# First loads, first slots, last slot, and the engines of relu and squares, changed in an eight-core decoder layer

**Trace summary.** The page is one execution under the profiler, slowest core; times in us unless marked ns, Lnnn a source line. Parts: engine busy times, 40 slices in busy tenths (PEclk is TensorE's granted clock), DMA queues, the critical chain, the costliest instruction groups (busy, mean ns, idle before and its releaser), DMA issues.

```text
span 892.4 us, 17805 instructions; the slowest of 8 cores (873.1 to 892.4 us)
## 1 busy us (share of the span) xinstructions
PE 770.1 (86%) x6169; PEld 533.6 (60%) x6212; DVE 399.6 (45%) x723; ACT 359.5 (40%) x775; POOL 238.6 (27%) x206
## 2 busy tenths in 40 slices
PE   0564867988989998947999999999999999999995
PEld 0242544556465674734788887658577485684862
DVE  0051373455628447494862036224353362643611
ACT  2143555666656666733431144223323233141311
POOL 3100454153343534662655431011110110201101
PEclk9977997999999999978999999999999999999998
DMA  7998866448978668984699815002023041120201
GB/s 216 267 305 239 217 225 210 152 184 120 183 238 269 213 201 257 342 294 172 203 279 291 290 73 190 1 24 74 2 104 86 24 132 36 60 84 24 72 1 48
DMA packets 83477, 142.79 MB, mean 160 GB/s; under 512 B 7002, under 2 KB 50718, under 8 KB 82350
## 3 DMA queue, kind: packets, MB, share of 16 engines
q1 hardware_dynamic: 83390, 141.65, 52.0%
HBM read 120.17 MB, written 21.92 MB: 159 GB/s over the span
## 4 chain that ended last, share of the span: by engine, by line
PE 68%; DMA 10%; DVE 7%; issue 4%; SPq 4%; ACT 4%; POOL 1%; DVEq 0%; ACTq 0%; POOLq 0%
PE ps L587 23%; PE ps L687 18%; PE ps L305 8%; PE ps L659 6%; DMA stg<-w_ada 3%; DMA stg<-w_in 3%; PE ps L311 3%; PE ps L368 2%; PE ps L286 1%; SPq L1644 1%; DMA x1scr<-xq 1%; DMA xn<-x_p 1%; PE ps L380 1%; DVE mixT L1211 1%; DVE hn L1105 1%
## 5 line engine op out<-in xcount | busy, mean ns | idle before, releaser
L687 PE MATMUL ps<-wdn,fT 128*128 128x512 bf16 x750 | 165.6, 379 | 1.1 <-issue 0.2
L706 ACT ACTIVATE rl<-ps 128x512 f32<-128x512 f32 (+1 forms) x136 | 75.1, 553 | 133.1 <-PE ps L587 97.0
L687 PEld LDWEIGHTS ps<-wdn,fT 128*128 128x128 bf16 x768 | 75.1, 98 | 89.3 <-issue 0.2
L1478 POOL TENSOR_TENSOR stg<-stg,ftmp 128x1024 f32<-128x1024 f32 x15 | 35.7, 2383 | 332.6 <-DVE ftmp L1120 332.6
L587 PE MATMUL ps<-hT,wup 128*128 128x256 bf16 (+1 forms) x1024 | 117.6, 276 | 3.9 <-ACT rlE L706 1.6
L1342 DVE TENSOR_TENSOR fT<-rl 128x512 bf16<-128x512 f32 x104 | 86.1, 845 | 65.8 <-ACT rl L706 65.8
L587 PE MATMUL ps<-hTb,wup 128*128 128x256 bf16 x1024 | 113.5, 273 | 0.1
L587 PEld LDWEIGHTS ps<-hT,wup 128*128 128x128 bf16 x1024 | 99.7, 98 | 20.7 <-issue 4.9
L587 PEld LDWEIGHTS ps<-hTb,wup 128*128 128x128 bf16 x1024 | 100.0, 98 | 12.6 <-issue 0.2
L1120 DVE SCALAR_TENSOR_TENSOR ftmp<-ps,stat,GA 128x1024 f32<-128x1024 f32 x31 | 39.8, 1282 | 148.2 <-ACT stat L753 148.1
L305 PE MATMUL ps<-hT,w_in_t 128*128 128x256 bf16 x768 | 93.5, 284 | 12.1 <-ACT w_in_t L716 11.5
(11 more groups left out here) (248 smaller groups left out, 932.7 us busy)
## 6 DMA issues: line engine op xcount, KB each, us to landing
stg<-w_ada SPq DMA_DIRECT2D x24, 1024.0 KB, 10.3
stg<-w_up SPq DMA_DIRECT2D x16, 1024.0 KB, 8.5
stg<-w_down SPq DMA_DIRECT2D x16, 1024.0 KB, 8.8
stg<-w_in SPq DMA_DIRECT2D x10, 1024.0 KB, 15.2
xn<-x_p SPq DMA_DIRECT2D x16, 512.0 KB, 7.5
mub<-muscr SPq DMA_DIRECT2D x16, 512.0 KB, 5.9
xq<-x_p SPq DMA_DIRECT2D x16, 512.0 KB, 8.1
x1scr<-xq SPq DMA_DIRECT2D x16, 512.0 KB, 5.9
```

Source lines behind the costliest of these rows:

```text
L687: ins = e.matmul(pv[:, half * 512:(half + 1) * 512], lhsT=fT[0][:, k, j * 128:(j + 1) * 128], rhs=wdn[:, k, half * 512:(half + 1) * 512], ...
L706: e.activation(out=out, in_=src, func=func, **kws_).then_inc(*sig("act", "read", *group))
L1478: e.tensor_tensor(out=x, in0=x, in1=ftmp[:, j, :], op=ALU.add).then_inc(*sig("pool", "res", tag, i, j))
```

**Starting point.**

| What | Before |
|---|---|
| time, median of 3 | 891.91 us |
| profiled execution, its own time | 894.25 us |
| span in the profile, slowest core (core 2) | 892.4 us |
| spans of the eight cores | 873.1 to 892.4 us |
| mean granted TensorE clock, by core | 0.959 to 0.972 |
| TensorE busy | 770.1 us, 86% |
| VectorE / ScalarE / GpSimd busy | 399.6 / 359.5 / 238.6 us |

**Reference program.**

```python
mod = silu(c) @ w_ada + b_ada                    # adaLN: c (17 rows a core) x (1024, 6144)
sh1, sc1, ga1, sh2, sc2, ga2 = split(mod, 6)
hn = rmsnorm(x, g_pre1) * (1 + sc1) + sh1
z = hn @ w_in                                    # (1024, 2568): q, k, v, o, gates, u
h, C1, n1, m1 = mlstm(q, k, v, logf, ig, C0, n0, m0)   # 4 heads x 128, chunkwise, causal
h = rmsnorm(h, g_head) * sigmoid(o)
p_out = pool_mixer(u, windows=(2, 4, 8, 16))     # trailing means, then w_pool and pool_scale
x = x + ga1 * rmsnorm(concat(h, p_out) @ w_out, g_post1)
hn2 = rmsnorm(x, g_pre2) * (1 + sc2) + sh2
f = square(relu(hn2 @ w_up))                     # (1024, 4096)
x = x + ga2 * rmsnorm(f @ w_down, g_post2)       # w_down (4096, 1024)
```

**Change tried.** The diff, cut to its core. In words:

- SyncE issues six w_ada pieces and x(0) before the small transfers; x(1), x(2) and the two bounces are issued at other places among the w_in and w_out pieces.
- VectorE multiplies silu and copies it out before its other constants; the two constants of ScalarE and TensorE that silu needs get signals of their own.
- Modulation rows 2 and 3 are summed over their four pieces in one PSUM bank; before, each piece had a bank and VectorE added them. In slots 0 and 1 the pieces stand at other places.
- The first two w_out pieces are cast by ScalarE (before, by GpSimd), as are blocks 2 and 3 of w_up.
- relu moves from ScalarE to VectorE, and the square from VectorE to ScalarE, for all tiles of the MLP.
- The last slot has another order on all engines, with eight PSUM banks in place of seven; the first w_down pieces come in another order, with waits of their own.

```diff
 UP7 = 16
+
+DOWN = ((0, 0), (0, 1), (0, 2), (1, 0), (0, 3)) + tuple((cb, q) for cb in range(1, 4) for q in range(4) if (cb, q) != (1, 0))
 ...
     PACE = {"g": (0.9, 6.0), "gt": (0.1, 2.0), "v": (1.75, 1.5), "o": (1.75, 1.5), "qk": (1.75, 1.5), "u": (1.75, 1.5), "st": (0.25, 3.0),
-            "kt": (0.25, 4.0), "ro": (1.0, 6.0), "wo": (3.5, 5.0), "hh": (0.25, 1.5), "hT": (0.5, 6.0), "up": (1.8, 1.3), "dn": (14.0, 4.0)}
 ...
 
-    def down_free(e):
-
-        for ev in (("o_n",), ("o_C",), ("o_pool",), ("o_ps1", 3), ("s_x1",), ("full", "hT", 9, 1), ("st_x1", 7, 0), ("st_x1", 7, 1), ("f", 0, UP7 - 2)):
+    def down_free(e, q):
+
+        events = ((("o_n",), ("o_pool",), ("o_ps1", 3), ("s_x1",), ("full", "ro", 7, 1)), (("full", "ro", 7, 1), ("htok", 7, 1), ("full", "hh", 7, 1)),
+                  (("o_C",), ("full", "hh", 7, 1), ("f", 0, UP7 - 2)), (("full", "hT", 9, 1), ("st_x1", 7, 0), ("st_x1", 7, 1)))
+        for ev in events[q]:
             e.wait_ge(*at(*ev))
 
 ...
 
-            bk = take(e, "ada", kind, p)
+            whole = kind < 4
+            if not whole or p == 0:
+                bk = take(e, "ada", kind, b=7) if whole else take(e, "ada", kind, p)
+            else:
+                bk = bank("ada", kind)
             n = ("ada", kind, p)
             e.wait_ge(*at("piece", *n))
             wv = staged(n, 2)
             for k in range(2):
                 for g in range(4):
                     ins = e.matmul(bk[32 * g:32 * g + 32, 0:256], lhsT=siluT[:, 2 * p + k, :], rhs=wv[:, k, g * 256:(g + 1) * 256],
-                                   start=(k == 0), stop=(k == 1))
+                                   start=(k == 0 and (p == 0 or not whole)), stop=(k == 1 and (p == 3 or not whole)))
             ins.then_inc(*sig("pe", "used", *n))
-            G.found[("full",) + n] = G.found[("used",) + n]
+            if not whole:
+                G.found[("full",) + n] = G.found[("used",) + n]
+            elif p == 3:
+                G.found[("full", "ada", kind)] = G.found[("used",) + n]
 
         def spread(kind):
 ...
         bk = take(e, "silT")
-        e.wait_ge(*at("const", "last"))
+        e.wait_ge(*at("const", "ident"))
 ...
             gates(i + 1)
-            if i == 0:
-                ada(2, 0); ada(2, 1)
-            else:
+            if i > 1:
                 ada(*late[2 * i - 2][1:])
                 if i == 6: ada(*late[11][1:])
             tm("v", i + 1, 0, 2); tm("v", i + 1, 1, 2)
+            if i == 0: ada(2, 0)
             if i == 1:
                 foldw(3); spread(2)
             if i >= 3: s_qC(4 * i - 12)
             readout(i, 0)
             if i == 0:
-                ada(2, 2); ada(2, 3)
+                ada(2, 1)
             else:
                 wo(i - 1, 0)
+            if i == 1: ada(*late[0][1:])
             if i >= 3: s_qC(4 * i - 11)
             tm("o", i + 1, 0, 3); tm("o", i + 1, 1, 3)
+            if i == 0: ada(2, 2)
             readout(i, 1)
+            if i == 0: ada(2, 3)
             if 1 <= i < 6:
                 ada(*late[2 * i - 1][1:])
 ...
         wo(6, 0)
+        clock["banks"] = 8
         readout(7, 0)
         up(0, 2, T)
+        wo(6, 1)
+        readout(7, 1)
         e.wait_ge(*at("upc", 1, 0)); e.wait_ge(*at("upc", 1, 1))
         up(0, 4, T)
-        readout(7, 1)
-        wo(6, 1)
-        hT_T(9)
         hh(7, 0)
         up(0, 6, T)
 ...
         s_mix()
         wo(7, 0)
-        s_wo()
         e.wait_ge(*at("upc", 3, 0)); e.wait_ge(*at("upc", 3, 1))
         up(0, 12, T)
+        hT_T(9)
+        s_wo()
+        wo(7, 1)
         s_sum(1)
-        wo(7, 1)
         up(0, 14, T)
 
 
-        clock["banks"] = 8
         for kk in range(2):
             e.wait_ge(*at("read", "hT", 9, kk))
 ...
 
+        def cast_out(p):
+
+            e.wait_ge(*at("piece", "wout", p))
+            if p == 0:
+                e.wait_ge(*at("ghcol"))
+            e.activation(out=w_out_t[:, 2 * p:2 * p + 2, :], in_=staged(("wout", p), 2), func=AF.Copy, scale=ghcol[:, 0:1]).then_inc(*sig("act", "woutc", p))
+            G.found[("used", "wout", p)] = G.found[("woutc", p)]
 ...
         e.wait_ge(*at("call"))
-        e.wait_ge(*at("const", "last"))
         small(("sil", 0), sil[:, :], call[:, :], AF.Exp, scale=-1.0)
+        e.wait_ge(*at("const", "one"))
         small(("sil", 1), sil[:, :], sil[:, :], AF.Ln, bias=onec[0:32, :])
         e.activation(out=sil[:, :], in_=sil[:, :], func=AF.Exp, scale=-1.0).then_inc(*sig("act", "sil", 2))
+        row_sums(0)
         e.wait_ge(*at("xs"))
         s_squares(0, xs[:, :])
-        row_sums(0)
         s_root(0)
         cast_win("u", 0)
 ...
 
-        relu_n = {"n": 0, "key": None, "before": None}
-
-        def relu(t, m, n):
-            r = (rlE if t == 0 and m < UP7 else rl)[:, relu_n["n"] % 2, :]
-            if relu_n["before"]:
-                e.wait_ge(*at("f", *relu_n["before"]))
-            relu_n["before"], relu_n["key"] = relu_n["key"], (t, m)
-            relu_n["n"] += 1
-            w = n if n > T else 2 * T
-            evac(("up", t, m), r[:, 0:w], bank("up", t, m)[:, 0:w], AF.Relu)
+        rn = {"n": 0}
+
+        def square(t, m, n):
+            r = (rlE if t == 0 and m < UP7 else rl)[:, rn["n"] % 2, :]
+            rn["n"] += 1
+            e.wait_ge(*at("read", "up", t, m))
+            dst = fT[t if t < 2 else 0]
+            if n > T:
+                e.activation(out=dst[:, m, :], in_=r[:, 0:T], func=AF.Square).then_inc(*sig("act", "fs_", t, m))
+                e.activation(out=fTs[:, m, :], in_=r[:, T:n], func=AF.Square).then_inc(*sig("act", "f", t, m))
+                G.found[("fs", m)] = G.found[("f", t, m)]
+            else:
+                e.activation(out=dst[:, m:m + 2, :], in_=r.rearrange("p (a n) -> p a n", a=2), func=AF.Square).then_inc(*sig("act", "f", t, m))
 
         for i in range(NT - 1):
 ...
+            hh_evac(i, 0)
+            u_evac(i + 1, 0); u_evac(i + 1, 1)
+            hT_half(i + 2, 0)
+            if i == 0:
 ...
-            hh_evac(i, 1)
-
-
-        row_sums(9)
-        relu(0, 0, T)
-        gate(7)
+
+        def cast_up(blk, half):
+            up_free(e, blk)
+            e.wait_ge(*at("upp", blk, half))
+            e.activation(out=wup[blk][:, 4 * half:4 * half + 4, :], in_=staged(("upp", blk, half), 4), func=AF.Copy).then_inc(*sig("act", "upc", blk, half))
+
 ...
+        e.wait_ge(*at("sil", 2))
+        e.tensor_tensor(out=sil[:, :], in0=sil[:, :], in1=call[:, :], op=ALU.mult).then_inc(*sig("dve", "sil"))
+        e.wait_ge(*at("full", "silT"))
+        e.tensor_copy(out=siluT[:, :, :].rearrange("p k m -> p (k m)"), in_=bank("silT")[:, 0:256]).then_inc(*sig("dve", "read", "silT"))
 ...
-        rn = {"n": 0}
-
-        def square(t, m, n):
-            r = (rlE if t == 0 and m < UP7 else rl)[:, rn["n"] % 2, :]
-            rn["n"] += 1
-            e.wait_ge(*at("read", "up", t, m))
-            dst = fT[t if t < 2 else 0]
-            if n > T:
-                e.tensor_tensor(out=dst[:, m, :], in0=r[:, 0:T], in1=r[:, 0:T], op=ALU.mult).then_inc(*sig("dve", "fs_", t, m))
-                e.tensor_tensor(out=fTs[:, m, :], in0=r[:, T:n], in1=r[:, T:n], op=ALU.mult).then_inc(*sig("dve", "f", t, m))
-                G.found[("fs", m)] = G.found[("f", t, m)]
-            else:
-                e.tensor_tensor(out=dst[:, m:m + 2, :], in0=r.rearrange("p (a n) -> p a n", a=2), in1=r.rearrange("p (a n) -> p a n", a=2),
-                                op=ALU.mult).then_inc(*sig("dve", "f", t, m))
+        relu_n = {"n": 0, "key": None, "before": None}
+
+        def relu(t, m, n):
+
+            r = (rlE if t == 0 and m < UP7 else rl)[:, relu_n["n"] % 2, :]
+            if relu_n["before"]:
+                e.wait_ge(*at("f", *relu_n["before"]))
+            relu_n["before"], relu_n["key"] = relu_n["key"], (t, m)
+            relu_n["n"] += 1
+            w = n if n > T else 2 * T
+            e.wait_ge(*at("full", "up", t, m))
+            e.tensor_scalar(out=r[:, 0:w], in0=bank("up", t, m)[:, 0:w], scalar1=0.0, scalar2=None, op0=ALU.max).then_inc(*sig("dve", "read", "up", t, m))
 ...
             head_sums(i, 0)
             pooled(i)
             head_rows(i, 0)
-            if i == 0: mod_part(2, 2); mod_part(2, 3); s_gates()
 ...
+            if i == 2: mod(3)
+            if 3 <= i < 6: mod_part(*late[2 * i - 1][1:])
             scale_rows(i + 2, 0); scale_rows(i + 2, 1)
 ...
         pooled(7)
-        for ev in (("pooled", 7), ("qa", 7, 1), ("wts", 7, 1), ("aL", 7, 1)):
-            e.wait_ge(*at(*ev))
-        square(0, 0, T)
-        scale_rows(9, 0); scale_rows(9, 1)
+        relu(0, 0, T)
+        state(7, 0)
         post("wo", 6, 0)
-        state(7, 0)
         head_sums(7, 0)
         head_rows(7, 0)
-        square(0, 2, T); square(0, 4, T)
+        relu(0, 2, T)
         state(7, 1)
         head_sums(7, 1)
+        post("wo", 6, 1)
+        relu(0, 4, T)
         head_rows(7, 1)
-        post("wo", 6, 1)
```

(170 more changed lines are left out.)

40 lines of the change are left out of this document (14 added, 26 removed).

**Forecast.** The prediction took TensorE's idle time in three stretches (up to 85 us, 85 to 150 us, the last slot) as what could be won. Its terms, 9 + 5 + 7 - 3 = 18 us, took 892 to 874 us, range 861 to 887 us.

**Effect.** Run time stayed within half a per cent, down by 0.25%.

The changed kernel takes 888.47 us, the median of its runs, against 891.05 us for the kernel before, measured beside it. The ratio is 0.9975, with a 95% interval of 0.9963 to 0.9986: faster by a quarter of a per cent. The forecast was 874 us. In some executions of any kernel the cores of one die run at a lower granted clock and the time is some per cent longer (one of the 20 of the changed kernel took 978.91 us, at 0.82 to 0.84); the ratios leave these out, and so does the median of the run that moves the modulation sum.

The account below looks back on a forecast made before the run.

Parts of the forecast that it names:

- first loads: Up to 85 us, TensorE waiting for weights: silu's 14 us become perhaps 9 us of earlier end of w_in.
- last slot: 380 to 440 us: eight banks and heads before the second tile win 7 of TensorE's 17.8 us idle.
- both engines keep up: MLP after 440 us: relu about 0.65 us, square 845 ns, against 1.75 us per column pair; the MLP stays as it is.
- 3 us as lost again in the pipelined slots: Pipelined slots between the first stretches and the last slot: some of the gain lost again, put at 3 us.
- the queue's stalls would go: 30 to 85 us: transfers already take 0.92 of DMA engines' time, so only the queue's stalls can be won, perhaps 9 us.
- First slots: 85 to 150 us: earlier x(2) and modulation pieces moved from their loads give back 5 of TensorE's 16.3 us idle.
- The strongest way to the other side: Last slot: relus queue behind VectorE's 1282 ns passes, first slots win nothing; about 898 us; slower by over 0.5%: 0.05.

**Why the prediction was wrong.**

The change was forecast to save 18 us and saved 2.6 us (891.05 to 888.47 us). The main cause of the small result is that the 10.7 us that it wins in slots 0 to 2 of the pipeline are given back in two places through one mechanism: a PSUM bank that TensorE wants is read late, because its reader stands behind other work in VectorE's fixed order. That costs 6.8 us in the MLP, where the forecast had nothing, and 5.5 us in slots 3 and 4. Besides, the first loads and the last slot, from which 9 and 7 us were forecast, gave 0.8 us and nothing. (Stage times are medians of the eight cores.)

- **Relu behind the state updates, 6.8 us.** The forecast said that both engines keep up with the up-projection, by comparing 0.65 us a relu with 1.75 us a pair of columns, and that the MLP after 440 us would stay as it was. The price was right (0.69 us) and the step failed: rates do not show a block. A normalised add and two state updates, 7.0 us on VectorE, stood beside ScalarE's first two relus; in the changed kernel VectorE makes them between its second relu and its third. So the third relu ends 10.1 us after the first began and not 8.4 us, and TensorE runs out of its four banks: four waits of 1.6 us, 59.1 us a tile in place of 57.4. With one of the two updates moved behind the eighth relu, and nothing else, the tiles take 57.3 us and the kernel 882.19 us.
- **The readout on a modulation piece's bank, 5.5 us.** The forecast put 3 us as lost again in the pipelined slots, without a reason. The loss was a real one with a cause of its own: moving modulation pieces changed which banks the allocator gives to later work, and in slots 3 and 4 the readout got banks that VectorE frees only behind the gate scans (6.5 us of waits in two). On the slowest core the granted clock falls from 1.00 to 0.50 with the longer of these waits, and over the eight cores TensorE's own work in the two slots takes 3 us longer (66.7 us before, 69.7 us after). With VectorE's sum of the piece ahead of the scans the two slots shrink from 38.9 and 37.4 to 33.7 and 33.6 us and the kernel takes 878.83 us.
- **Both moves together** give 873.63 us, 17 us under the kernel before. That this is near the forecast's 18 us is in part luck: the terms are not the forecast's, as the next three points say, and slots 3 and 4 alone are then 3.4 us shorter than before the change, where the forecast had a loss.
- **First loads, forecast 9 us, measured 0.8 us at the start of slot 0.** Silu was indeed ready 13 us earlier, but the last w_ada products came only 2.1 us earlier and the last w_in piece 2.7 us earlier (86.2 against 88.9 us, medians). The forecast read 84.7 us as the landing of the last w_in piece in the kernel before; that is the eighth of ten, and ScalarE could cast the last one only at 90.30 us. The step that failed is that the queue's stalls would go; they moved. 16 small transfers are now issued from 22.3 to 37.3 us, before the first w_in piece (not tried by itself). And the gate rows' write stands in front of the last two w_in pieces; it landed after 10.4 us, where it had taken 3.0 us. With that round trip put behind the w_in pieces slot 0 began 4.4 us earlier, yet the kernel took 892.13 us, and from 97 to 137 us TensorE waited 2.5 to 5.6 us on each core for w_ada pieces, where the changed kernel has 1.3 us at most. Part of the 2.7 us is lost again to the clock: on the slowest cores the last 32 products of the k block of w_in take 5.64 us, mostly at 0.50, where they took 3.66 us at 1.00.
- **First slots, forecast 5 us, measured 10.7 us in slots 0 to 2.** Here the direction was right and the size too small. With x(2) alone put back to its old place the kernel took 893.25 us, 4.8 us more, and slots 0 to 2 grew by 3.5 us by the median: that one load's place is about a third of the 10.7 us. TensorE's own busy time in these slots fell by 3.6 us (105.3 to 101.7), with the clock at 1.00 in slots 1 and 2 after 0.95 and 0.96. How the rest is shared between the modulation sums in one PSUM bank, their places and the cast of w_out on ScalarE was not tried.
- **Last slot, forecast 7 us, measured none** (52.7 us before, 54.1 us after, from its first up-projection to its last output projection). Eight banks and another order did not shorten it. TensorE still waits 10.3 us there for VectorE's relu of a bank (9.3 us for ScalarE's before). With that relu some 7 us earlier in VectorE's order the time stayed at 889.08 us, and other waits of 4.5 and 3.8 us took its place. So that bank alone does not set this slot's length. That the chain of the heads, through VectorE and ScalarE, sets it is likely and not shown, and its cause stays open.

The strongest way to the other side, as the forecast named it, held relus behind VectorE's passes in the last slot, and a wait of TensorE for a bank at each. The mechanism was the right one and the place the wrong one.

**What to carry to other kernels.**

When the engine that empties PSUM is changed, list what stands in front of each emptying in the new engine's order, sum it as a block, and set it against the time in which TensorE fills the banks that are left; average rates will agree and tell nothing. Do this for the old order too: here the block was not new, only its place. When work that takes PSUM banks is moved, print which request now lands on whose bank, even in stages that the change does not touch. And an early start ahead of a queue that is in order wins only what the next wait of that queue leaves. Count a wait of several us with the clock that falls with it: here 6.5 us of waits cost some 3 us more.

**What the runs showed of the hardware.**

A tiny write to memory took longer the closer it stood behind large loads: the gate rows' write (4 KB) landed after 3.0 us in the kernel before, where the last of four 1 MB loads had been issued 12 us ahead of it. It landed after 10.4 us in the changed kernel, 2 us behind the last of four such loads, and after 10.7 us with the round trip put last, directly behind six. That the loads are the cause fits these three and was not tried by itself.

The granted clock fell from 1.00 to 0.50 when TensorE stood idle for 4.0 us in slot 3 of the changed kernel, and stayed at 1.00 from 620 to 850 us, where TensorE waits 1.6 us once a tile.

VectorE's small operations stretch while GpSimd works. Last slot, VectorE and then GpSimd:

```profile
378.47 2.06 DVE L1231 TENSOR_TENSOR hd<-sq,uc 128x4 f32<-128x4 f32 x1
380.64 1.73 DVE L1232 SCALAR_TENSOR_TENSOR hd<-hd 128x4 f32<-128x4 f32 x1
...
389.04 0.15 DVE L1231 TENSOR_TENSOR hd<-sq,uc 128x4 f32<-128x4 f32 x1
389.30 0.16 DVE L1232 SCALAR_TENSOR_TENSOR hd<-hd 128x4 f32<-128x4 f32 x1
```

```profile
378.17 2.34 POOL L1511 TENSOR_TENSOR xq<-xq,ftmp 128x1024 f32<-128x1024 f32 x1 [8.74 <-DVE ftmp L1161]
380.46 1.89 POOL L1554 CAST wup<-stg 128x2048 bf16<-128x2048 f32 x1
```

Kernel after, slowest core. Four columns take 2.06 us beside GpSimd's add, ending when it ends (380.53 against 380.51 us), 1.73 us beside its cast (380.64 + 1.73 = 382.37 against 382.35 us), and 0.15 us when GpSimd is idle. The Trainium skill, page SBUF — State Buffer, section "SBUF: two separate sides", says that VectorE and GpSimd share one port pair as an exclusive lock, which a VectorE operation with two inputs in SBUF also needs, and that the loser blocks for the whole instruction; the two ends above agree with it. So part of the last slot's head chain is waiting for GpSimd, 3.5 us in this pair of operations. So is part of the block in the MLP: the first update's 2.52 us multiply, which takes 0.68 us in the second update, stands beside a GpSimd add that ends at 711.11 us.
